# Queries of the first PEER head from the transposed residual, and the second head's queries and ranking moved behind gather steps

### Which function is being tuned?

```python
def rmsnorm(x, g):
    return x * lax.rsqrt(jnp.mean(x * x, axis=-1, keepdims=True) + EPS) * g

def layer_ab(h, ...):          # 8 stick-breaking heads of 64 and 4 GLA heads, one projection in, one out
    o_sb = stick_breaking(q_sb, k_sb, v_sb)
    o_g = gla(q_g, k_g, v_g, log_a)               # chunks of 64 tokens, a state carried from chunk to chunk
    o_g = rmsnorm_per_head(o_g) * gla_norm * silu(g_g)
    return concat([o_sb, o_g]) @ w_out

def peer(h, w_q, subkeys, u_tab, v_tab):          # 8 heads, top 16 of 128 x 128 experts each
    q = (h @ w_q).reshape(t, 8, 2, 128)
    scores = einsum('thpd,hpnd->thpn', q, subkeys)
    top_s, top_i = top_k(scores, 16)              # each half
    best_s, pos = top_k(top_s[0][:, None] + top_s[1][None, :], 16)
    gate = softmax(best_s)
    # for each of 128 (head, k) pairs, a row of u_tab and one of v_tab for each token:
    act = gelu(einsum('td,tkd->tk', h, u_tab[idx]))
    return einsum('tk,tkd->td', gate * act, v_tab[idx])

x = x + layer_ab(rmsnorm(x, g0), ...);  x = x + peer(rmsnorm(x, g1), ...)     # layer 0
x = x + layer_c(rmsnorm(x, g2), ...);   x = x + peer(rmsnorm(x, g3), ...)     # layer 1
out = rmsnorm(x, g4)
```

### Which lines change?

- Stick-breaking keys are kept in one tile `kT` with two heads on 128 partitions, and a score matmul reads the 64 partitions of its head, where each head had 128 partitions with half of them zero. Heads are put into batches by parity.
- Of the GLA work, only what block 0 needs (state 0, scores of block 0, keys of chunk 0) stays ahead of the output projection; the rest comes later.
- The residual itself is transposed as soon as each half of it is summed (OHALF, XT), multiplied by the gain (XTAKE), and head 0's queries are made from it in two halves; the factor of the norm is applied when the scores are copied (DTAKE). The scaled `hs` is made after the ranking of head 0, whose two selections are joined in one (`pick_both`).
- Head 1's queries stand behind steps 0 to 2 and its ranking behind steps 4 to 9; the gate projection of block 1 (GG 1) is split behind steps 6 and 9, GLAREAD 1 behind 3; later queries, PROJV and OUT pieces are shifted by some steps.
- The ring uses six slots up to step 18 and all seven from there (the seventh held the gate's weights).

```diff
+FIRST_SLOTS = (0, 1, 2, 3, 4, 6)
+JOINED = 18
+CYCLE = (5, 0, 1, 2, 3, 4, 6)
+SLOT_OF = [FIRST_SLOTS[t % len(FIRST_SLOTS)] if t < JOINED else CYCLE[(t - JOINED) % SLOTS] for t in range(4 * STEPS)]
...
 def parts_of_layer0():
-    out = [(1, ("TOPK", *SECOND[:2], 1, 4)), (2, ("GLASTAT", 1)), (3, ("TOPK", *SECOND[:2], 1, 5)), (3, ("GLAMEAN", 1)), (4, ("GLAOUT", 1)),
-           (6, ("GLAT", 1)), (7, ("GLATAKE", 1)), (13, ("PROJV", 1)), (15, ("VMORE", 1, 1)), (17, ("VMORE", 1, 2)),
-           (19, ("VMORE", 1, 3)), (20, ("VTAKE", 1)), (21, ("SOUT", 1)), (22, ("STAKE", 1)), (23, ("SPATIAL",)), (37, ("CAUSAL",))]
+    out = [(0, ("QPROD", *SECOND)), (1, ("QMORE", *SECOND, 1)), (2, ("QTAKE", *SECOND)), (2, ("KV", 2)), (2, ("QDOT", *SECOND)),
+           (3, ("DTAKE", *SECOND)), (3, ("GLAREAD", 1)), (6, ("GG", 1)), (9, ("GGMORE", 1)), (10, ("GLASTAT", 1)), (11, ("GLAMEAN", 1)),
+           (12, ("GLAOUT", 1)), (14, ("GLAT", 1)), (15, ("GLATAKE", 1)), (18, ("PROJV", 1)), (20, ("VMORE", 1, 1)), (22, ("VMORE", 1, 2)),
+           (24, ("VMORE", 1, 3)), (25, ("VTAKE", 1)), (26, ("SOUT", 1)), (27, ("STAKE", 1)), (28, ("SPATIAL",)), (41, ("CAUSAL",))]
...
-    return (out + projected(5, 0, 0, 1) + ranked(16, 0, 0, 2, 1.2) + ranked(25, 0, 0, 3, 2)
+    return (out + ranked(4, *SECOND[:2], 1) + projected(10, 0, 0, 1) + ranked(20, 0, 0, 2, 1) + ranked(28, 0, 0, 3, 2)
...
-           ("GG", 0), ("KD",), ("GS",), ("GV", 0), ("QKEYS", 0), ("WOUT",), ("SOUT", 0), ("STAKE", 0), ("KV", 0),
+           ("GG", 0), ("KD", 0), ("GS", 0), ("GV", 0), ("QKEYS", 0), ("WOUT",), ("SOUT", 0), ("STAKE", 0), ("KV", 0),
...
-           ("GLASTAT", 0), ("GLAMEAN", 0), ("GLAOUT", 0), ("GLAT", 0), ("GLATAKE", 0), ("OUT", 0, 0, 2), ("OUT", 0, 0, 3), ("OUT", 0, 1, 2), ("OUT", 0, 1, 3),
-           ("VEC", "ffn0", 0), ("STICKZ", 2), ("STICKZ", 3), ("OADD", 0), *normed_now("ffn0", 0),
-           ("TRANSPOSE", (0,), "ffn0"), ("HTAKE", (0,), "ffn0")]
-        + scored(0, 0, 0, (0,)) + [("DTAKE", 0, 0, 0, (0,)), ("SPREAD", 0), ("STICKZ", 4), ("STICKZ", 5), ("QPROD", *SECOND), ("QMORE", *SECOND, 1),
-                                   ("SOFT", 2, 3, 4, 5)]
+           ("GLASTAT", 0), ("GLAMEAN", 0), ("GS", 1), ("GLAOUT", 0), ("GLAT", 0), ("KD", 1), ("GLATAKE", 0), ("OUT", 0, 0, 2), ("OUT", 0, 0, 3),
+           ("OHALF", 0), ("OUT", 0, 1, 2), ("XT", 0), ("OUT", 0, 1, 3), ("XTAKE", 0), ("OADD", 0), ("QPROD", *FIRST), ("XT", 1), ("STICKZ", 2),
+           ("XTAKE", 1), ("NORM", "ffn0", (0,)), ("NMEAN", "ffn0", 0), ("NRECIP",), ("QMORE", *FIRST, 1), ("STICKZ", 3),
+           ("QTAKE", *FIRST), ("QDOT", *FIRST), ("DTAKE", *FIRST), ("STICKZ", 4), ("STICKZ", 5), ("SOFT", 2, 3, 4, 5)]
         + ranked_now(0, 0, 0)
-        + [("QTAKE", *SECOND), ("SOFTLN", 2, 3, 4, 5), ("GV", 1), ("QDOT", *SECOND), ("DTAKE", *SECOND), ("LOG", 2, 3, 4, 5)] + ranked_now(0, 0, 1)[:4]
-        + [("GG", 1), ("GEXP", 0, 0, 1), ("STICKE", 2), ("STICKE", 3), ("KV", 1), ("STICKE", 4), ("STICKE", 5), ("GLAREAD", 1)]
+        + [("KV", 1), ("SOFTLN", 2, 3, 4, 5), ("GV", 1), ("LOG", 2, 3, 4, 5), ("VEC", "ffn0", 0), ("NSCALE", "ffn0", 0), ("SPREAD", 0),
+           ("STICKE", 2), ("STICKE", 3), ("STICKE", 4), ("STICKE", 5)]
...
-                        if t >= SLOTS:
-                            pool.wait_ge(rows_used, t - SLOTS + 1)
+                        if USE_OF[t] > 1:
+                            pool.wait_ge(rows_used, t - len(FIRST_SLOTS) + 1 if t < JOINED else t - SLOTS + 1)
...
-                    act.wait_ge(masks, N_MASKS)
-                    w = halves(await_bank(act, bank + 3))
-                    for j in range(2):
-                        for r in range(2):
-                            rows = slice(64 * r, 64 * r + 64)
-                            last = nc.scalar.activation(kz[rows, 4 + 2 * j + r, :], w[rows, j, :], ACT.Copy)
-                    last.then_inc(free[(bank + 3) % WB], 1)
+                    nc.scalar.activation(kT[:, 2:4, :], halves(await_bank(act, bank + 3)), ACT.Copy)\
+                        .then_inc(free[(bank + 3) % WB], 1)
...
+            def first_queries(n, half):
+
+                own_copies(BANKS["XT", half], 1)
+                pe.wait_ge(first_chunk_in, 16)
+                w = work[n % WB] if half else claim_bank(pe, n)
+                for t in range(2):
+                    for k in range(half * 4, half * 4 + 4):
+                        last = nc.tensor.matmul(w[:, t * P:(t + 1) * P], first_chunk[:, k, t * P:(t + 1) * P],
+                                                hT[:, k, 0:P], start=(t == 0 and k == 0), stop=(k == KT - 1), skip_group_check=True)
+                if half:
+                    last.then_inc(full[n % WB], 1)
```

More of the change, by code:

```diff
@@ L35 @@
 N_CONSTS = 2
-N_MASKS = 17
+N_MASKS = 16
 IDENT_MASKS = 2
@@ L79, in in_batch, with place_in_batches @@
     if i < 2:
-        return [(hd, 0, 0) for hd in range(4 * i, 4 * i + 4)]
-    return [(hd, kb, 1) for hd in (2 * i - 4, 2 * i - 3) for kb in range(NBLK)]
-STICK_BANK = (0, 1, 2, 3, 0, 1)
+        return [(2 * k + i, 0, 0) for k in range(4)]
+    first = (i - 2) // 2 * 4 + i % 2
+    return [(hd, kb, 1) for hd in (first, first + 2) for kb in range(NBLK)]
+def place_in_batches(hd, b):
+    return 4 * (hd % 2) + hd // 2 if b == 0 else hd // 4 * 4 + hd % 2 * 2 + hd % 4 // 2
+STICK_BANK = (0, 1, 2, 3, 0, 1)
+FFN0_SCALE = 2
+FIRST_SLOTS = (0, 1, 2, 3, 4, 6)
+JOINED = 18
+CYCLE = (5, 0, 1, 2, 3, 4, 6)
+SLOT_OF = [FIRST_SLOTS[t % len(FIRST_SLOTS)] if t < JOINED else CYCLE[(t - JOINED) % SLOTS] for t in range(4 * STEPS)]
+USE_OF = [SLOT_OF[:t + 1].count(SLOT_OF[t]) for t in range(4 * STEPS)]
 GAINS = ("ffn0", "ffn1", "final")
@@ L206, in parts_for @@
     return ranks_for(b) + projected(25, 1, b, 2) + projected(53, 1, b, 3)
-SECOND = (0, 0, 0, (1,))
+FIRST, SECOND = (0, 0, 0, (0,)), (0, 0, 0, (1,))
 def parts_of_layer0():
-    out = [(1, ("TOPK", *SECOND[:2], 1, 4)), (2, ("GLASTAT", 1)), (3, ("TOPK", *SECOND[:2], 1, 5)), (3, ("GLAMEAN", 1)), (4, ("GLAOUT", 1)),
-           (6, ("GLAT", 1)), (7, ("GLATAKE", 1)), (13, ("PROJV", 1)), (15, ("VMORE", 1, 1)), (17, ("VMORE", 1, 2)),
-           (19, ("VMORE", 1, 3)), (20, ("VTAKE", 1)), (21, ("SOUT", 1)), (22, ("STAKE", 1)), (23, ("SPATIAL",)), (37, ("CAUSAL",))]
-    out += [(step, ("OUT", 1, n, q)) for n, steps in enumerate(((24, 26, 28, 30), (43, 46, 48, 51))) for q, step in enumerate(steps)]
-    out += [(53, ("OADD", 1))] + normed(54, "ffn0", 1)
-    out += [(59, ("TRANSPOSE", (1,), "ffn0")), (60, ("HTAKE", (1,), "ffn0")), (62, ("SPREAD", 1))]
-    return (out + projected(5, 0, 0, 1) + ranked(16, 0, 0, 2, 1.2) + ranked(25, 0, 0, 3, 2)
[L221 to L224, removed]
@@ new lines, in parts_of_layer0 @@
+    out += [(step, ("OUT", 1, n, q)) for n, steps in enumerate(((29, 31, 33, 35), (48, 51, 53, 56))) for q, step in enumerate(steps)]
+    out += [(58, ("OADD", 1))] + normed(59, "ffn0", 1)
+    out += [(64, ("TRANSPOSE", (1,), "ffn0")), (65, ("HTAKE", (1,), "ffn0")), (67, ("SPREAD", 1))]
+    return (out + ranked(4, *SECOND[:2], 1) + projected(10, 0, 0, 1) + ranked(20, 0, 0, 2, 1) + ranked(28, 0, 0, 3, 2)
+            + projected(39, 0, 0, 2) + ranked(49, 0, 0, 4, 1.5) + ranked(59, 0, 0, 5, 2)
+            + projected(65, 0, 0, 3) + ranked(76, 0, 0, 6, 2) + ranked(88, 0, 0, 7, 2)
+            + projected(76, 0, 1, 0, 3) + projected(88, 0, 1, 1, 3) + projected(99, 0, 1, 2, 3) + projected(111, 0, 1, 3, 3)
+            + ranked(100, 0, 1, 0, 1.5) + ranked(110, 0, 1, 1, 2) + ranked(121, 0, 1, 2, 1))
@@ L697, in _ @@
                 after(pool.memset(tile, value))
-            for tile in (kz, qz, kdz):
+            for tile in (qz, kdz):
                 after(pool.memset(tile, 0.0))
@@ L725, in _ @@
                 elif kind == "GS":
[L726 to L733, removed]
+                    b = args[0]
+                    pool.wait_ge(free[bank % WB], bank // WB + 1)
+                    pool.affine_select(out=scT[:, b], in_=scT[:, b], compare_op=ALU.is_ge, fill=0.0, base=0,
+                                       pattern=[[0, GH], [1, P]], channel_multiplier=-1).then_inc(scores_masked, 1)
+                    pool.wait_ge(scores_masked, 2 * b + 1)
+                    pool.memset(scT[0:GC, b, :, GC:P], 0.0).then_inc(scores_masked, 1)
                 elif kind == "GATHER":
@@ L738, in _ @@
                         pool.wait_ge(experts_ready, 1 + IDS_ORDER[layer, b, step // TOPK])
-                        if t == 2:
+                        if t == 1:
+                            n = BANKS["KV", 1]
+                            pool.wait_ge(full[n % WB], n // WB + 1)
+                        elif t == 2:
                             n = BANKS["GV", 1]
@@ L758, in _ @@
             links = [0]
-            seen = {"dve": 0, "norm": 0, "root": 0}
+            seen = {"dve": 0, "norm": 0, "root": 0, "spread": 0}
             def link(ins):
@@ L891, in _ @@
                 elif kind == "KD":
[L893 to L897, removed]
```

(109 more changed lines are left out.)

124 lines of the change are left out of this document (75 added, 49 removed).

### Where does the old version spend its time?

The page is one execution under the profiler, slowest core; times in us unless marked ns, Lnnn a source line. Parts: engine busy times, 40 slices in busy tenths (PEclk is TensorE's granted clock), DMA queues, the critical chain, the costliest instruction groups (busy, mean ns, idle before and its releaser), DMA issues.

```text
span 1590.9 us, 15053 instructions
## 1 busy us (share of the span) xinstructions
PE 1389.8 (87%) x4442; PEld 554.6 (35%) x4442; DVE 1011.0 (64%) x2676; ACT 653.4 (41%) x1866; POOL 590.8 (37%) x538
## 2 busy tenths in 40 slices
PE   7999988899985999998997999999989788697776
PEld 6655424244431223332241424225324234141211
DVE  1229676778884777743456857565666877777744
ACT  1517343544443335332254433334335455444433
POOL 1002444445442334343334333334334435444431
PEclk9999999999998999999999999999999999999999
DMA  7417999999999999999999999999999999999997
GB/s 311 161 60 278 422 420 416 421 421 418 421 408 422 407 422 399 422 418 422 421 399 422 378 422 421 422 421 421 421 421 380 421 420 400 421 421 421 421 421 290
DMA packets 89298, 622.66 MB, mean 391 GB/s; under 512 B 9840, under 2 KB 12544, under 8 KB 14208
## 3 DMA queue, kind: packets, MB, share of 16 engines
q0 software_dynamic: 73728, 536.90, 81.7%
q1 hardware_dynamic: 15312, 84.52, 13.1%
q10 hardware_dynamic: 176, 0.28, 0.1%
HBM read 620.61 MB, written 1.05 MB: 391 GB/s over the span
## 4 chain that ended last, share of the span: by engine, by line
PE 40%; DMA 37%; DVE 12%; ACT 5%; issue 4%; POOL 1%; SPq 0%; POOLq 0%; DVEq 0%; ACTq 0%
DMA ring<-in_peer_uv,experts 37%; PE acc L1706 21%; DVE ring L1342 6%; PE work L1466 6%; PE work L1449 4%; PE work L1438 3%; PE acc L1480 1%; ACT diag L961 1%; PE acc L1668 1%; ACT gelus L959 1%; ACT gelus L958 1%; POOL ring L751 1%; PE work L1420 1%; PE work L1394 1%; DMA weights<-in_ab_w_in 1%
## 5 line engine op out<-in xcount | busy, mean ns | idle before, releaser
L1706 PE MATMUL acc<-ring,diag 128*64 128x512 f32 x2048 | 884.5, 616 | 177.6 <-ACT diag L961 176.5
L751 POOL DMA_INDIRECT ring<-in_peer_uv,experts x512 | 580.0, 1133 | 906.2 <-PE acc L1706 764.8
L1342 DVE CUSTOM_DVE_ANT_0 ring<-ring,hs 128x1024 f32<-128x1024 f32 x512 | 624.8, 1226 | 437.2 <-DMA ring<-in_peer_uv,experts 428.5
L1706 PEld LDWEIGHTS acc<-ring,diag 128*64 128x64 f32 x2048 | 227.9, 138 | 747.0 <-ACT diag L961 401.9
L958 ACT ACTIVATE gelus<-dots 128x1 f32<-128x1 f32 x512 | 103.2, 202 | 716.4 <-DVE dots L1342 715.7
L961 ACT ACTIVATE diag<-pair_ident,gelus 128x64 f32<-128x64 f32 x512 | 178.0, 348 | 16.7
L959 ACT ACTIVATE gelus<-gelus,gates 128x1 f32<-128x1 f32 x512 | 150.8, 295 | 16.6
L1466 PEld LDWEIGHTS work<-hT,weights 128*128 128x128 f32 x480 | 58.0, 196 | 32.6 <-issue 32.5
L1466 PE MATMUL work<-hT,weights 128*128 128x128 f32 x480 | 64.6, 287 | 4.9 <-issue 4.9
L1449 PE MATMUL work<-weights,hT 128*128 128x512 f32 x128 | 64.1, 624 | 0.0
L958 ACT ACT_TABLE_LOAD x40 | 51.3, 1283 | 0.7
(11 more groups left out here) (270 smaller groups left out, 1027.6 us busy)
## 6 DMA issues: line engine op xcount, KB each, us to landing
weights<-in_c_w_in SPq DMA_DIRECT2D x12, 1024.0 KB, 16.7
ring<-in_peer_uv,experts POOLq DMA_INDIRECT x512, 12.3
weights<-in_peer_w_q SPq DMA_DIRECT2D x8, 1024.0 KB, 9.3
weights<-in_ab_w_in SPq DMA_DIRECT2D x6, 1024.0 KB, 8.0
mixT<-in_c_w_in SPq DMA_DIRECT2D x6, 1024.0 KB, 9.5
more<-in_c_w_in SPq DMA_DIRECT2D x6, 1024.0 KB, 9.5
weights<-in_ab_w_out SPq DMA_DIRECT2D x4, 1024.0 KB, 8.1
more<-in_peer_w_q SPq DMA_DIRECT2D x3, 1024.0 KB, 9.4
```

The lines of the kernel that those rows point to most:

```text
L751: pool.indirect_dma_start(ring[:, t % SLOTS, :], None, uv_rows, bass.IndirectOffsetOnAxis(ap=experts[:, b, step:step + 1], axis=0))\
L1342: nc.vector.tensor_tensor_reduce(out=ring[:, k, 0:D], in0=ring[:, k, 0:D], in1=hs[:, b, step % 2, :], scale=1.0, scalar=0.0, op0=ALU.mult, ...
L1706: last = nc.tensor.matmul(acc[2 * b + n][rows, :], diag[:, k, :], ring[:, k, D + n * CH:D + (n + 1) * CH], start=False, stop=True, skip_gr ...
```

### How fast was the old version?

| what | value |
|---|---|
| time, median of 3 runs | 1588.66 us (1588.55 to 1590.32) |
| the profiled execution, time / span | 1592.65 us / 1590.9 us |
| busy: PE, DVE, ACT, POOL | 1389.8, 1011.0, 653.4, 590.8 us |
| DMA over the span | 622.66 MB, mean 391 GB/s |
| the queue of gathers | 536.90 MB, 81.7% of 16 engines' span |
| first gather issued | 131.16 us |
| DMA share 80 to 120 us / 200 to 240 us | 0.15 / 1.01 |
| granted PE clock, 160 to 200 us | 1.00 |

### What was expected?

The prediction took the DMA engines as full from the first gather to the end. The first gather would come 5.7 us earlier, about 2.5 us would go and 3.2 stay: 1585.4 us, range 1581.5 to 1590.0.

### What happened to the run time?

Change in run time: +1.3%.

The changed kernel takes 1610.61 us (median of 4 runs, 1609.18 to 1612.26) against 1589.46 us of the kernel before beside it: a ratio of 1.0133, 95% interval 1.0116 to 1.0151. It is slower by some 21 us. Its profiled span (first to last instruction of one execution) is 1609.7 us, 18.8 us over the 1590.9 us of before; the profiled execution of before took 1592.65 us, some 3 us over its median here, so 18.8 is on the low side. Lines L1784, L1392, L773 and L1516 of it are L1706, L1342, L751 and L1466 of the kernel before.

The account below looks back on a forecast made before the run.

Parts of the forecast that it names:

- That the end moves by the earlier start less the idle DMA time: Gather stream to the end: bytes unchanged, so the end moves only by the earlier first gather less new idle DMA time.
- The start at 125.5 us: First gather, once head 0 is ranked: forecast to go out at 125.5 us instead of 131.16, 5.7 us earlier.
- The savings that the prediction named: Before the first gather: key copy 0.9 us, GLA work 2.5 less 1.3 returning, norm and queries 4, joined selections 0.2.
- I expect about 2.5 us of the lead to go: Gather loop: of the 5.7 us earlier start, about 2.5 us would be lost and 3.2 us reach the end.
- the delay of the slots: Around step 19: slots released up to 4 or 5 us later, with some 15 us of TensorE work moved between steps.
- some 5 us of queued gathers: DMA queue: gathers land 10.0 us after issue, so perhaps 5 us can be lost before the DMA engines run dry.
- One slot fewer up to step 18: Gather ring up to step 18: one slot fewer, counted as 2.5 us of stream.
- The way to the other side: Near steps 6 to 25: TensorE falls behind beyond the queue, stream loses some 9 us, ending near 1592 us; slower 0.13.

### Why was the prediction wrong?

The main cause of the measured outcome: work that other engines must finish first was set into the queue of VectorE, and of SyncE, behind steps 2 to 9 of the gather loop, ahead of steps that needed none of it. The loop stopped at it, and the DMA engines, which had been full there before (share 1.01 to 1.02), stood idle for 23.6 us between 140 and 220 us. The loss was made by step 19, whose gather went out 22.3 us late; the last gather was 18.8 us late. With all that work put back ahead of the loop and the later steps of layer 0 as before, but with the new start and the six slots kept, the kernel took 1587.13 us, 0.9974 of the kernel before, where the change had 1.0133.

- **That the end moves by the earlier start less the idle DMA time** held roughly. The start came 7.4 us earlier, the idle time was 23.6 us, and the difference of 16.2 us stands against 18.8 us in span of one execution and 21.1 us by the medians; over the change and six variants of it the two agree within 3.2 us by the spans and 4.9 us by the medians. The claim under it, that the DMA engines of the kernel before are nowhere less than 1.02 busy up to the tail, was not so: from 900 to 920 us their share was 0.88 and 0.89, and over windows of 10 us the idle time from 220 to 1550 us adds up to 6.5 us (5.8 us in the changed kernel, so it does not make the difference).
- **The start at 125.5 us** was about right: 123.73 us. The savings that the prediction named (0.9, 2.5 less 1.3, 4 and 0.2 us) add up to 6.3 us, and it took 5.7. Measured, the last sum of the residual began 3.0 us earlier, of which 0.94 us is the shorter key copy and 0.2 us an opening that happened to be quicker, so some 1.9 us came from the scores, sums and transposes where 1.2 were expected. From that sum to the scores of head 0 it gave 4 us; it went from 11.3 us (109.52 to 120.81) to 7.5 us (106.48 to 113.97), 3.8 us less. The ranking up to the first issue went from 10.4 to 9.8 us, 0.6 instead of 0.2 us.
- **"I expect about 2.5 us of the lead to go"** is the step that failed: the DMA engines stood idle for 23.6 us. It summed TensorE's added work, 15 us, and set the delay of the slots (4 or 5 us) against some 5 us of queued gathers. The size that matters was not TensorE's time but where each engine stands in its own order of work. Moving only the gate projection of block 1 out of the loop changed the ratio from 1.0133 to 1.0036; it had held VectorE for 8.5 us, and SyncE with the next heads' weights until 180.85 us. Issuing only those weights earlier gave 1.0082. Moving only the GLA sum of chunk 2, before which VectorE stood 15.5 us, gave 1.0074, because VectorE then stood 12.3 us before the second head's scores. The single moves overlap and do not add up.
- **One slot fewer up to step 18**, counted as 2.5 us, does not make the loss: the kernel that is faster than before has six slots too. It is not shown to be free. In that kernel the sixth gather went out at 144.53 us against 140.71 us before, since it had to wait for the stick-breaking sums, and of its lead of 5.4 us 1.1 us were left at the eighth gather. All seven kernels with six slots left the DMA engines idle for 4.2 to 6.1 us between 140 and 150 us, the kernel before not at all. What the seventh slot would be worth with the new start was not tried.
- **The way to the other side** was named as TensorE falling behind by more than the queue covers, ending near 1592 us. The direction was this one; the size was not, and TensorE did not fall behind under its work but stood waiting: from 180 to 200 us it was busy for 9.66 of 20 us. The gather of step 19 went out 22.3 us later than before (204.01 against 181.75 us), not 4 or 5 us.
- **The named work itself** (queries behind steps 0 to 2, ranking behind 4 to 9) still costs time with the two worst waits gone: with the gate projection and the GLA sum both ahead the kernel took 1593.92 us, 1.0025, against 0.9974 with all put back. With the queries ahead too it took 1592.12 us, 1.0004, no difference from the kernel before that can be told. What still keeps that kernel from the 0.9974 of the one with all put back stays open: the ranking, the later steps, or TensorE's clock, which was 0.68 from 160 to 180 us there against 1.00.

The new order itself held the hint: VectorE, in order, would meet the product of the gate before step 10, and that product needs matmuls queued behind step 9. Following that one chain, from TensorE to ScalarE to VectorE and back to TensorE, would have pointed to the stop. The Trainium skill, in "Perfetto Trace Analysis", section "Optimization Strategy", says to find the gaps on the engine one optimizes for and to determine what each was waiting for. The traces here agree: the 15.5 and the 8.5 us on VectorE named two of the knots directly.

### What carries over to other kernels?

When work is set behind steps of a loop that several in-order engines walk, do not sum engine time: for each piece write down which engine must finish before which can go on, and what stands behind it in that engine's queue, SyncE's loads among them. It should help to put the consumer of such a piece some steps after its producer, not behind the same step; no run here tried that. An earlier start of a transfer-bound stream is worth only what the stream keeps; sum its idle time by windows and set it against the lead. And look at the first gathers one by one: in most of the kernels here half of the lead or more was gone by the eighth.

### What did the runs show of the hardware?

- Waiting cost TensorE twice, once for the wait and once for the clock behind it. After 7.16 us of idle time in the changed kernel the matmuls of one step took 3.67 us, where they took 1.93 us in the kernel with the gate projection ahead (at 142.86 us), and the next queries 3.76 instead of 2.05 us; the mean granted clock from 180 to 200 us was 0.57, most of that stretch at the lower of its two levels, 1.2 instead of 2.4 GHz. The Trainium skill, in "TensorE: Matmul & The Clock Gate", section "HAM oscillation — how this bites in real kernels", describes such throttling after a wait for data; the trace agrees, here with a wait for another engine. The same is seen earlier in the changed kernel: after 3.98 us of idle time the copy of the residual into PSUM, from 138.60 us, took 3.75 us against 1.98 us before, and the granted clock from 138 to 143 us was 0.50. How much of the loss the slower clock makes was not measured apart.
- Two batches of score matmuls, one reading the lower 64 partitions and one the upper, took 1.71 us for 16 records (from 113.39 us; one such batch alone, 8 records from 111.66 us, took 1.16 us), against 1.95 us for 16 records on 128 partitions before. That the two halves ran partly together is only argued.
- Kernels with the same order up to the first gather issued it between 123.7 and 126.1 us (123.73, 123.94, 123.88, 125.66, 126.06 us). The spread of 2.3 us, a third of the lead of 7.4 us, is there by 42 us: the key copy began at 39.81, 40.02, 39.96, 41.74 and 42.13 us, and from it to the first gather each took 83.92 or 83.93 us. In the changed kernel the projection ahead of that copy took 27.87 us for 128 records, in the one with the GLA sum ahead 29.98 us. Why is open.
